# Routing and first expert slot of a mixture-of-experts block: first slot's tokens listed and gathered ahead of the rest, bias work moved and regrouped

## The edit

The change has four parts. (1) The counts of choices per expert, and each choice's position, come from one running sum on VectorE and two products, where TensorE had 4 + 10 small ones. (2) Slot 0's token ids, those of expert 0, are found from these counts by a one-hot compare and 4 narrow products before the rest of the routing; GpSimd gathers the rows at once. TensorE then does slot 0's transposes and its gate product before the gate matrix transposes and the list products. (3) The expert bias rows are loaded and turned into columns in the second block, between `turn_x(2)` and `router(2)`, in the experts' natural order, so each slot gets its own expert's number by a further small product. (4) The down-bias sums keep the gate matrix and the bias rows in 4 groups of 32 partitions, two tiles of tokens at a time, and are placed around slot 0's up product. The order of ScalarE's and VectorE's work for slot 0 changes with it; the softmax gates are computed after the expert order.

```diff
@@ -1633,6 +1635,8 @@
             G.W.upto(sp, len(G.W.plan))
             sp.dma_start(G.w_router[:], A["w_router_2"][0].rearrange("(k p) n -> p k n", p=P)).then_inc(G.router_in, 16)
             sp.dma_start(G.b_router[:], A["b_router_2"][0:1, :].to_broadcast([P, EXPERTS])).then_inc(G.router_in, 16)
+            for m, name in enumerate(("b_gate_2", "b_up_2")):
+                sp.dma_start(bias_rows[:, m, :], A[name][0]).then_inc(bias_rows_in, 16)
...
+            act.wait_ge(bias_turned, 1)
+            nc.scalar.copy(G.bias_T[:].rearrange("p (e q) -> p q e", q=2 * KB),
+                           ps[:, 0, :].rearrange("p (q e) -> p q e", e=EXPERTS)).then_inc(G.bias_ok, 1)
             copy_x(3)
...
+            pe.wait_ge(q["y_read"], 3)
+            pe.wait_ge(bias_rows_in, 32)
+            for m in range(2):
+                for n in range(KB):
+                    rows = paired_rows(bias_rows[:, m, (n % 2) * HALF:(n % 2 + 1) * HALF], n // 2)
+                    x = nc.tensor.matmul(ps[:, 0, (m * KB + n) * EXPERTS:(m * KB + n + 1) * EXPERTS], rows,
+                                         G.ident[0:EXPERTS, 0:EXPERTS], start=True, stop=True)
+            x.then_inc(bias_turned, 1)
             router(2)
...
-        sp.dma_start(X.b_down[:], A["b_down_2"][0]).then_inc(X.down_rows_in, 16)
         X.prefetch(sp)
+        for t in range(T):
+            sp.dma_start(X.b_down[t * E:(t + 1) * E, :], A["b_down_2"][0]).then_inc(X.down_rows_in, 16)
 
     @block.gpsimd
     def _(pool):
         pool.wait_ge(G.h_out, 16 * T)
-        pool.wait_ge(list_ok, 1)
-        nc.gpsimd.tensor_copy(X.ids[:], G.slot_tokens[:, 0:1]).then_inc(ids_ok, 1)
-        pool.wait_ge(ids_ok, 1)
+        pool.wait_ge(first_ids_ok, 1)
         nc.gpsimd.indirect_dma_start(X.xg[:], None, G.h_dram[:, :], bass.IndirectOffsetOnAxis(X.ids[:, 0:1], 0))\
             .then_inc(G.xg_in, 16)
...
-        act.wait_ge(share_turned, 1)
-        nc.scalar.copy(X.share_T[:], ps[0:E, 5, :]).then_inc(tables_ok, 1)
-        act.wait_ge(tables_ok, 1)
...
-        pe.wait_ge(q["mem_ok"], 1)
+        pe.wait_ge(cum_ok, T + 1)
+        nc.tensor.matmul(ps[:, 1, 0:(T + 1) * E], G.ones[:], cum.rearrange("p t e -> p (t e)"), start=True, stop=False)
+        nc.tensor.matmul(ps[:, 1, 0:T * E], G.strict[:], mem[:].rearrange("p t e -> p (t e)"), start=False, stop=True)\
+            .then_inc(q["cnt_done"], 1)
+        pe.wait_ge(first_hot_ok, 1)
         for t in range(T):
-            m = nc.tensor.matmul(ps[:, 2, 0:E], G.ones[:], mem[:, t, :], start=(t == 0), stop=(t == T - 1))
-        m.then_inc(q["cnt_done"], 1)
-        for t in range(T):
-            for b in range(t):
-                nc.tensor.matmul(ps[:, 1, t * E:(t + 1) * E], G.ones[:], mem[:, b, :], start=(b == 0), stop=False)
-            m = nc.tensor.matmul(ps[:, 1, t * E:(t + 1) * E], G.strict[:], mem[:, t, :], start=(t == 0), stop=True)
-        m.then_inc(q["cnt_done"], 1)
-
-        pe.wait_ge(share_ok, 1)
-        for t in range(T):
-            x = nc.tensor.transpose(ps[0:E, 5, t * P:(t + 1) * P], share[:, t, :], G.ident[:])
-        x.then_inc(share_turned, 1)
+            m = nc.tensor.matmul(ps[:, 3, 0:1], first_hot[:, t, :], tok2[:, t:t + 1], start=(t == 0), stop=(t == T - 1))
+        m.then_inc(first_listed, 1)
+
         one = G.ones[0:E, :]
         pe.wait_ge(place_ok, 1)
         nc.tensor.matmul(ps[:, 6, 0:E], one, diag[:], start=True, stop=True).then_inc(hop, 1)
@@ -2145,19 +2159,25 @@
         nc.tensor.matmul(ps[0:E, 7, 2 * E:2 * E + 1], tab[:, 0, :], G.ones[0:E, 0:1], start=True, stop=True)\
             .then_inc(hop, 1)
         pe.wait_ge(before_ok, 1)
-        nc.tensor.matmul(ps[:, 6, 2 * E:3 * E], one, before[:], start=True, stop=True).then_inc(hop, 1)
+        nc.tensor.matmul(ps[:, 6, 2 * E:3 * E], one, before[:], start=True, stop=True)
+        nc.tensor.matmul(ps[0:E, 6, 3 * E:3 * E + 1], before[:], G.ones[0:E, 0:1], start=True, stop=True).then_inc(hop, 1)
         pe.wait_ge(Z_ok, 1)
         nc.tensor.matmul(ps[:, 7, 4 * E:4 * E + LIST], one, Z[:], start=True, stop=True).then_inc(hop, 1)
-        pe.wait_ge(tables_ok, 1)
-        pe.wait_ge(X.down_rows_in, 16)
-        X.bias_product(ps, 0, 4).then_inc(G.bias_sum, 1)
-        X.bias_product(ps, 1, 0).then_inc(G.bias_sum, 1)
+
+    def list_products(pe):
+        pe.wait_ge(share_ok, 1)
+        for t in range(T):
+            x = nc.tensor.matmul(ps[t * E:(t + 1) * E, 5, 0:P], share[:, t, :], G.ident[:], start=True, stop=True,
+                                 tile_position=(0, t * E))
+        x.then_inc(share_turned, 1)
         for c in range(TK):
             pe.wait_ge(q["hot_ok"], c // 8 + 1)
-            x = nc.tensor.matmul(ps[:, 3, 0:2 * LIST], colhot[:, c, :],
+            x = nc.tensor.matmul(ps[:, 4, 0:2 * LIST], colhot[:, c, :],
                                  slothot[:, c].rearrange("p a s -> p (a s)"), start=(c == 0), stop=(c == TK - 1))
         x.then_inc(q["list_done"], 1)
-        X.turn_bias(pe, ps, 0)
+        pe.wait_ge(own_ok, 1)
+        nc.tensor.matmul(ps[:, 2, 0:LIST], G.ones[0:E, :], own_slots[:], start=True, stop=True).then_inc(hop, 1)
+    G.list_products = list_products
...
-        dve.wait_ge(q["exp_ok"], T)
-        step(nc.vector.reciprocal(gsum[:, 1, :], gsum[:, 0, :]))
-        step(nc.vector.tensor_tensor(G.gates[:], ex[:], bc_last(gsum[:, 1, :], TOP_K), ALU.mult))
-        step(nc.vector.tensor_tensor(pick[:], oh[:], bc_last(G.gates[:].rearrange("p t k -> p (t k)"), E), ALU.mult))
-        nc.vector.tensor_reduce(share[:], pick[:].rearrange("p (t k) e -> p t e k", k=TOP_K), AX_X, ALU.add)\
-            .then_inc(share_ok, 1)
-
+        nc.vector.memset(cum[:, 0, :], 0.0).then_inc(cum_ok, 1)
+        dve.wait_ge(q["mem_ok"], 1)
+        for t in range(T):
+            dve.wait_ge(cum_ok, t + 1)
+            nc.vector.tensor_tensor(cum[:, t + 1, :], cum[:, t, :], mem[:, t, :], ALU.add).then_inc(cum_ok, 1)
+        nc.vector.tensor_scalar(others[:], mem[:, :, 0], -float(2 * S), float(2 * S), ALU.mult, ALU.add).then_inc(others_ok, 1)
+        dve.wait_ge(others_ok, 1)
         dve.wait_ge(q["cnt_done"], 1)
-        step(nc.vector.tensor_tensor(cmpn[:], bc_last(ps[:, 2, 0:E], MOST - 1), bc_mid(steps[:], E), ALU.is_gt))
+        step(nc.vector.tensor_tensor(first_at[:], ps[:, 1, 0:T * E].rearrange("p (t e) -> p t e", e=E)[:, :, 0], others[:],
+                                     ALU.add))
+        nc.vector.tensor_tensor(first_hot, bc_mid(rank[:], T), bc_last(first_at[:], P), ALU.is_equal)\
+            .then_inc(first_hot_ok, 1)
+
+        step(nc.vector.tensor_tensor(cmpn[:], bc_last(ps[:, 1, T * E:(T + 1) * E], MOST - 1), bc_mid(steps[:], E), ALU.is_gt))
         step(nc.vector.tensor_reduce(nrow[:], cmpn[:], AX_X, ALU.add))
+        dve.wait_ge(first_listed, 1)
+        nc.vector.tensor_scalar(X.ids[:], ps[:, 3, 0:1], upper[:, 0:1], None, ALU.add).then_inc(first_ids_ok, 1)
         step(nc.vector.tensor_scalar(nrow[:], nrow[:], 1.0, None, ALU.add))
...
+        dve.wait_ge(q["exp_ok"], T)
+        step(nc.vector.reciprocal(gsum[:, 1, :], gsum[:, 0, :]))
+        step(nc.vector.tensor_tensor(G.gates[:], ex[:], bc_last(gsum[:, 1, :], TOP_K), ALU.mult))
+        step(nc.vector.tensor_tensor(pick[:], oh[:], bc_last(G.gates[:].rearrange("p t k -> p (t k)"), E), ALU.mult))
+        nc.vector.tensor_reduce(share[:], pick[:].rearrange("p (t k) e -> p t e k", k=TOP_K), AX_X, ALU.add)\
+            .then_inc(share_ok, 1)
         step(nc.vector.tensor_tensor(cmpp[:], bc_last(sel[:], MOST - 1), bc_mid(steps[:], TK), ALU.is_ge))
         step(nc.vector.tensor_reduce(over[:], cmpp[:], AX_X, ALU.add))
         nc.vector.scalar_tensor_tensor(out=col[:], in0=over[:], scalar=-float(CAP), in1=sel[:], op0=ALU.mult, op1=ALU.add)
         dve.wait_ge(hop, 3)
+        dve.wait_ge(share_ok, 1)
...
+        step(nc.vector.tensor_copy(s_col[:], ps[0:E, 6, 3 * E:3 * E + 1]))
+        step(nc.vector.tensor_tensor(e_col[:], s_col[:], n_col[:], ALU.add))
+        step(nc.vector.tensor_scalar(own_slots[:], iota[0:E, 0:LIST], s_col[:, 0:1], own, ALU.is_ge, ALU.mult))
+        nc.vector.scalar_tensor_tensor(out=own_slots[:], in0=iota[0:E, 0:LIST], scalar=e_col[:, 0:1], in1=own_slots[:],
+                                       op0=ALU.is_lt, op1=ALU.mult).then_inc(own_ok, 1)
...
+        nc.vector.tensor_copy(G.slot_gates[:], ps[:, 4, LIST:2 * LIST])
+        nc.vector.tensor_scalar(G.slot_place[:], ps[:, 4, 0:LIST], 0.5, None, ALU.mult).then_inc(place_list_ok, 1)
+        nc.vector.tensor_scalar(G.slot_tokens[:], ps[:, 4, 0:LIST], upper[:, 0:1], None, ALU.add).then_inc(list_ok, 1)
+        dve.wait_ge(hop, 5)
+        nc.vector.tensor_scalar(G.slot_bias[:], ps[:, 2, 0:LIST], 2.0 * KB, None, ALU.mult).then_inc(own_ok, 1)
+        dve.wait_ge(own_ok, 2)
...
-    def bias_product(self, ps, t, b):
-
-        for h in range(2):
-            x = self.nc.tensor.matmul(ps[:, b + h, :], self.share_T[:, t * P:(t + 1) * P],
```

(161 more changed lines are left out.)

4 lines of the change are left out of this document (removed).

## What the kernel has to compute

```python
def routed_experts(x, w_router, b_router, w_gate, b_gate, w_up, b_up, w_down, b_down):
    logits = (xt @ w_router + b_router).astype(jnp.float32)
    top_vals, top_idx = lax.top_k(logits, TOP_K)          # 4 of 32
    gates = jax.nn.softmax(top_vals, axis=-1)
    order = jnp.argsort(flat_e)                           # choices sorted by expert, padded to blocks
    ...
    def expert_block(args):
        xb, e = args
        gt = jnp.minimum(xb @ w_gate[e] + b_gate[e], SWIGLU_LIMIT)
        up = jnp.clip(xb @ w_up[e] + b_up[e], -SWIGLU_LIMIT, SWIGLU_LIMIT)
        hid = gt * jax.nn.sigmoid(SWIGLU_ALPHA * gt) * (up + 1.0)
        return hid @ w_down[e] + b_down[e]
    ...
    out = jnp.zeros((T + 1, D), x.dtype).at[row_tok].add(y_rows * row_gate[:, None])[:T]

def second_block(x, ...):
    mix = token_mixer(x, ...)
    h = layer_norm_2(DEEPNORM_ALPHA_2 * x + mix, ln1_g, ln1_b)
    ffn = routed_experts(h, w_router, b_router, w_gate, b_gate, w_up, b_up, w_down, b_down)
    return layer_norm_2(DEEPNORM_ALPHA_2 * h + ffn, ln2_g, ln2_b)
```

## Where the time went without the edit

| | |
|---|---|
| time, median of 3 | 2361.32 us (2361.21 to 2361.9) |
| profiled execution, its own time | 2359.89 us |
| its span in the profile | 2357.7 us |
| mean granted TensorE clock | 0.973 of full speed |
| PE busy over the span | 2257.8 us (96%) |
| DVE, ACT, POOL busy | 877.2, 644.6, 270.7 us |
| DMA mean | 242 GB/s; 407 to 423 in the expert loop's later slices |

### Its profile

One profiled execution on the slowest core, in us unless ns is written; L12 is line 12 of the kernel. 1 busy time (PEld: TensorE's weight loads), 2 busy tenths in 40 slices (PEclk: granted clock), 3 DMA queues, 4 the chain that ended last, 5 costly groups with the idle time before them and its releaser, 6 DMA issues. The chain is left out here.

```text
span 2357.7 us, 27201 instructions
## 1 busy us (share of the span) xinstructions
PE 2257.8 (96%) x9691; PEld 1070.7 (45%) x9692; DVE 877.2 (37%) x1562; ACT 644.6 (27%) x849; POOL 270.7 (11%) x257
## 2 busy tenths in 40 slices
PE   6998999989899999989998999999999999999998
PEld 2444665544657566535445333333333333333332
DVE  1882666643444454532535111112111121111126
ACT  1211232221010000001301534444343443444430
POOL 4461111000000000000300110001001011010112
PEclk8999999989999999999995999999999999999999
DMA  8563322210722321141007869999999999999997
GB/s 324 196 204 83 88 55 100 99 54 1 303 71 86 129 71 72 54 149 51 1 27 282 342 277 390 421 423 412 422 422 407 422 417 419 422 409 423 422 413 297
DMA packets 139445, 569.42 MB, mean 242 GB/s; under 512 B 12312, under 2 KB 47309, under 8 KB 88173
## 3 DMA queue, kind: packets, MB, share of 16 engines
q1 hardware_dynamic: 123584, 527.89, 56.5%
q0 software_dynamic: 6272, 20.62, 2.2%
q10 hardware_dynamic: 9516, 19.99, 2.2%
HBM read 544.53 MB, written 23.92 MB: 241 GB/s over the span
## 5 line engine op out<-in xcount | busy, mean ns | idle before, releaser
L2558 PE MATMUL banks<-expert_ring,slot_token_gate 128*64 128x512 f32 x2880 | 638.6, 595 | 5.2 <-DMA expert_ring<-in_w_up_dram 3.1
L2558 PEld LDWEIGHTS banks<-expert_ring,slot_token_gate 128*64 128x64 f32 x2880 | 202.6, 137 | 401.6 <-issue 388.0
L2494 ACT COPY expert_ring<-expert_ring 128x2048 f32 x176 | 324.4, 1896 | 74.3 <-DMA expert_ring<-in_w_gate_dram 62.9
L2558 PE MATMUL banks<-expert_ring,slot_xT_gate 128*64 128x512 f32 x1440 | 328.6, 598 | 1.7 <-issue 1.0
L2558 PEld LDWEIGHTS banks<-expert_ring,slot_xT_gate 128*64 128x64 f32 x1440 | 100.3, 137 | 188.7 <-issue 182.2
L2671 DVE TENSOR_SCALAR col_onehot<-banks,slot_gates 128x512 f32<-128x512 f32 x45 | 33.8, 751 | 402.6 <-PE banks L2558 402.6
L521 PE MATMUL banks<-hT,weight_ring 128*128 128x512 f32 x320 | 142.5, 605 | 5.8 <-DMA weight_ring<-in_w_in_dram 4.9
L2656 DVE TENSOR_TENSOR slot_token_gate<-banks,expert_bias_T 128x512 f32<-128x512 f32 x45 | 31.1, 692 | 298.5 <-PE banks L2528 297.6
L1419 PE MATMUL banks<-hT,weight_ring 128*128 128x256 f32 x512 | 114.2, 383 | 4.7 <-PEq L2780 3.8
L1135 PE MATMUL banks<-weight_ring,mix_scaled 128*128 128x512 f32 x256 | 113.7, 605 | 3.5 <-DVE mix_scaled L1173 3.5
L785 PE MATMUL banks<-hT,weight_ring 128*128 128x512 f32 x256 | 116.0, 603 | 0.0
(11 more groups left out here) (456 smaller groups left out, 2530.7 us busy)
## 6 DMA issues: line engine op xcount, KB each, us to landing
expert_ring<-in_w_gate_dram SPq DMA_DIRECT2D x128, 1024.0 KB, 14.7
expert_ring<-in_w_up_dram SPq DMA_DIRECT2D x128, 1024.0 KB, 13.2
expert_ring<-in_w_down_dram SPq DMA_DIRECT2D x128, 1024.0 KB, 12.1
weight_ring<-in_w_ada_dram SPq DMA_DIRECT2D x12, 2048.0 KB, 10.7
weight_ring<-in_w_in_dram SPq DMA_DIRECT2D x8, 2048.0 KB, 11.6
weight_ring<-in_w_ff_in_dram SPq DMA_DIRECT2D x8, 2048.0 KB, 11.7
weight_ring<-in_w_ff_out_dram SPq DMA_DIRECT2D x8, 2048.0 KB, 13.2
weight_ring<-in_w_in_dram SPq DMA_DIRECT2D x24, 512.0 KB, 6.2
```

The costliest lines, as they stand in the source:

```text
L2494: nc.scalar.copy(flat_ring[:, c * size:(c + 1) * size], flat_ring[:, bass.ds(source + c * size, size)])\
L2558: x = nc.tensor.matmul(ps[h * CAP:(h + 1) * CAP, bank, :], lhs[:, k % 4, (k // 4) * CAP:(k // 4 + 1) * CAP], X.ring[:, m, k, h * HALF:(h + ...
```

## Forecast, written ahead of the run

The prediction took TensorE to pace the loop, so an earlier slot 1 gate product moves the end about equally: 9.5 us gained less 1.5 for the turns is 8 us, giving 2353.5 us, between 2348.5 and 2359.5.

## On the chip

About level: a run takes 0.32% more time than it did.

The changed kernel takes 2366.12 us (2362.25 to 2370.57), the kernel before, timed beside it, 2359.48 us (2353.75 to 2363.85). The ratio is 1.0032, with a 95% interval of 1.0024 to 1.0039: slower by 5.7 to 9.2 us where 8 us less were forecast. The profiled execution has a span of 2364.8 us, 7.1 more than before.

The account below looks back on a forecast made before the run.

Parts of the forecast that it names:

- What bounds the stretch: Router to end: TensorE paces the loop, so bringing slot 1's gate product forward moves the end by about as much.
- Ids, gather, list: Slot 0 in routing: ids at 1263, rows about 1271, gate product 1273 to 1282, list products until about 1288 us.
- The turns: Bias turns before router(2): 5.3 us at low clock against 1.65 us idle, costing 1 to 3.6 us, taken as 1.5.
- The first slot's gain: Slot 1's gate product starts at 1304 to 1307 us, not 1315.1: 8 to 11 us earlier, taken as 9.5.
- strongest way to the other side: Low clock through first slot's products, 10.8 us each; turns delay router in full, 3.6 us lost: no gain, 2362 us.

## Looking back

### Why the prediction was wrong

The changed kernel is 6.6 us slower because two costs that the change brings are larger than what it gains at the first slot. The main one is the place of the bias turns, the 16 small products that turn the expert bias rows into columns. Put between the transposes of the third token tile and its router product, and added alone to the kernel before, they made it 5.75 us slower (ratio 1.0025, 1.0015 to 1.0035). The second is that slot 2's rows come late: 5.0 us in the traces, of which moving slot 1's transposes forward gave 4.2 us back. The gain at the first slot was 4.7 us in the traces, where 9.5 were forecast. From the forecast of 8 us less to the 7.1 us more of the profile, the turns make 4.9 us (about 2 of them the clock, see below), the first slot 4.8, slot 2's rows 5.0, and the loop behind slot 0's down product 2.4; 2.0 go the other way in work that the change does not touch.

**What bounds the stretch: half right.** The prediction said that whatever brings slot 1's gate product forward moves the end by about as much. From slot 0's down product on this held: the stretch behind it takes 1033.9 to 1037.0 us in eight profiles whose routing starts up to 9.6 us apart. From slot 1's gate product it did not: it starts 0.4 us earlier in the profile of the changed kernel (1314.7 us against 1315.1), and what follows it is 7.5 us longer.

**Ids, gather, list: right.** The ids of slot 0 were forecast 7 us behind the start of routing and came at 7.6, its rows at 15 and came at 16, its gate product was to take 9 us and took 9.0. The list was to be done at 32 us and its products ended at 31.

**The turns: mis-sized, 1.5 us taken, 4.2 to 4.6 at equal clock, 6.4 between the two profiles.** The forecast set 5.3 us of work against an idle gap of 1.65 us and took off more, having called the 5.3 us low-clock work. It was that only in part: in the trace of the kernel before the granted clock was 1.00 for the first 2.0 us of these turns and 0.53 for the rest. In the changed kernel's profile the turns took 6.1 us, since the granted clock fell in their midst. Where the clock fell behind them they took 3.97 us, but then the third tile's router product, pushed behind the fall, took 3.62 us in place of 1.97. This router product was missing from the sum. Profile windows of the changed kernel (stretch, its length, PE, PEld, DVE, ACT and POOL busy, clock as a share of full, DMA) show the fall while TensorE was busy:

```profile
1238.00:1239.90 1.90, 1.90 (x19) 1.73 (x18) 1.87 (x3) 0.00 (x0) 0.00 (x0) 1.00 0.00 0
1239.90:1242.00 2.10, 2.10 (x16) 2.10 (x15) 2.00 (x6) 1.16 (x3) 0.00 (x0) 0.76 0.00 0
1242.00:1244.00 2.00, 2.00 (x11) 2.00 (x11) 1.54 (x6) 0.00 (x0) 0.00 (x0) 0.50 0.13 53
```

The same fall in the kernel before, without the turns:

```profile
1242.00:1244.00 2.00, 0.41 (x4) 0.41 (x4) 1.93 (x5) 1.16 (x3) 0.00 (x0) 1.00 0.00 0
1244.00:1246.00 2.00, 2.00 (x19) 2.00 (x18) 1.90 (x8) 0.00 (x0) 0.00 (x0) 0.92 0.12 49
1246.00:1250.00 4.00, 3.21 (x16) 2.82 (x15) 1.03 (x5) 0.59 (x1) 0.00 (x0) 0.50 0.27 107
```

The clock was 1.00, at 2.4 GHz, and fell to 0.50, 1.2 GHz, between 1240 and 1242 in the changed kernel. It stayed there through the rest of the second block and through routing, where PE pauses for up to 7.58 us, until 1282, 4 us into slot 0's gate product. Ahead of the fall PE shows no gap, only the router product, the transposes and the turns behind the last products of 512 columns. The Trainium skill, in "TensorE: Matmul & The Clock Gate", section "Part 1: The HAM clock gate (the "warmup" mystery)", puts the low clock down to idle time of the engine; the trace of the changed kernel does not bear that out. The turns do not bring the fall on either. It comes 3.8 or 6.5 us behind the start of the second tile's router product, in profiles with the turns in this place (three at 3.8, two at 6.5) and without them (one and two). What chooses between the two is not shown. At equal fall the turns delay the start of routing from 16.7 or 16.8 us behind that product to 20.9, or from 18.6 to 23.1 or 23.3; the profile of the kernel before had the late fall and that of the changed kernel the early one, which is why they differ by 6.4. The 5.75 us of the times has an interval of 3.5 to 8.3 us, which covers both. With the turns put back into routing the kernel was only 2.5 us faster than the changed one (ratio 1.0021, 1.0012 to 1.0030, not clear of noise): 2.4 us were lost again there.

**The first slot's gain: mis-sized, 9.5 us taken and 4.7 measured.** The forecast let the bias sums start when the list was done. The down-bias rows, 4 loads of 128 KB, are issued behind 12 MB of weights and land 24.2 us from issue, and TensorE stood idle for 6.62 us. This wait is not worth its length. With these rows loaded first, slot 1's gate product moved by 2.0 us only, from 54.4 to 52.5 us behind the start of routing, because ScalarE has to move the second expert's gate weights, which end 16 MB of loads, before it does slot 0's sigmoid and hands over slot 1's rows. The forecast knew of these moves and had their transfers end near 1299. In the trace of the kernel before the last of these loads is issued between 1275 and 1276 us and lands 28.5 us later, near 1304. With the last move of 1.9 us and, behind it, the table load, sigmoid and copies of ScalarE (3.0 us in the profile with the rows first), an estimate puts slot 1's gate product near 1309, 53 us behind the start of routing, where the forecast had 1304 to 1307. In four profiles (transposes early, rows first, both, all three) this start lies at 52.3 to 53.9 us, against 59.2 before, so in what was tried listing the first slot early gave at most 6.9 us in this order of the weight loads. The wait that is left has a price too: with the rows first, TensorE was idle for 7.73 us ahead of this product, and half of it then took 6.00 us in place of 3.65.

**Missed altogether: slot 2's rows, 5.0 us.** The change puts slot 1's transposes behind slot 0's up product, right in front of slot 1's gate product. Slot 2's gather waits for them, since it fills the same tile, and took 7.4 us from issue to landing; before, it had a whole up product and half a gate product more. TensorE waited 3.00 us for the rows, and the clock was low behind the wait (5.35 us for 16 instructions in place of 3.65), so slot 0's down product came 13.1 us behind slot 1's gate product in place of 8.1. With the transposes moved to the middle of the up product it was 8.1 again and the kernel took 2361.9 us, 4.2 less.

With all three mended (turns back in routing, transposes early, rows first) the kernel took 2358.6 us, ratio 0.9999 to the kernel before (0.9990 to 1.0008). The prediction's strongest way to the other side, a low clock through the first slot and 3.6 us lost in the second block, named the turns and gave them too little, did not have slot 2's rows, and kept the clock low for longer than it was: slot 0's gate product took the 9.0 us of the main forecast and not 10.8. Its 2362 us were still under the result.

What stays open: behind slot 0's down product the kernels with the new order take 1035.0 to 1037.0 us, the two with the old order 1034.6 and 1033.9. The view of waits from 1345 us on shows it as TensorE waiting for the up weights, w_up, first the kernel before and then the changed one (total, times, longest):

```profile
PEld banks L2558 <- DMA expert_ring<-in_w_up_dram: 10.5, 11, 1.7
```

```profile
PEld banks L2588 <- DMA expert_ring<-in_w_up_dram: 12.6, 11, 1.9
```

Why the loads come 1 to 2 us later in sum was not tried. Nor was the give-back of 2.4 us when the turns, and the loads of their rows, went back into routing.

### What to carry to other kernels

Before work is moved into a gap, add all of it that does not fit, and what the product behind it costs if it slides past a fall of the clock: here 1.65 us of gap took in 4.0 to 6.2 us of small products, and where they ran fast the router product behind them ran slow. And compare profiles at an equal clock: 16.8 against 23.1 us was 4.2 to 4.6 us of turns and the rest a clock that also fell early in a profile without them. When one step is pulled forward, follow the second to arrive as well, such as the landing of later loads and the copies behind it on another engine, because the wait in front is worth only the distance to it (6.6 us of wait gave 2.0). And see which buffer each moved step frees: a transpose that moves behind a product takes the next gather with it.

### What the runs showed of the hardware

In all eight profiles the granted clock fell to half 3.8 or 6.5 us behind the start of the second tile's router product, where the products of 512 columns end. Up to the fall the engine had router products of 32 columns and transposes, and with them either a pause of 1.65 us (three profiles) or the turns of 32 rows by 32 columns and no pause (five profiles). The same 32 instructions of the turns took 3.97 us where the clock held and 6.14 to 6.19 where it fell in their midst.

The bias sums in row groups ran two at a time: 8 instructions of 32x512 took 3.78 us at the low clock, where 4 instructions on one row group took 3.76 us at the same clock (0.50) before; at the full clock the 8 took 1.99 us. The Trainium skill has this in "TensorE: Matmul & The Clock Gate", section "Why this matters for your kernels", as products that run at the same time when their rows lie in different row groups; the trace agrees, with a factor of 1.99 for two groups.

Four loads of 128 KB behind 12 MB on the same queue landed after 24.2 us, where one such load ahead of the weights took 2.5 us in the kernel before, and the four of them 2.7 us with the rows first. While they came in, the core's DMA moved 309 GB/s in the mean (1291.5 to 1298 us), against 422 just before; with the rows first it moved 419 from 1290 to 1302 us.
